# The context stream's layer computed in steps between the experts' matmuls, its weight chunks issued from GpSimd's queue

**Profile.** One profiled execution on the slowest core, in us unless ns is written; L12 is line 12 of the kernel. 1 busy time (PEld: TensorE's weight loads), 2 busy tenths in 40 slices (PEclk: granted clock), 3 DMA queues, 4 the chain that ended last, 5 costly groups with the idle time before them and its releaser, 6 DMA issues.

```text
span 1310.2 us, 11987 instructions
## 1 busy us (share of the span) xinstructions
PE 1181.6 (90%) x4999; PEld 683.9 (52%) x4999; DVE 306.2 (23%) x689; ACT 211.6 (16%) x400; POOL 17.9 (1%) x37
## 2 busy tenths in 40 slices
PE   6999999999998888887878878899999999989998
PEld 5846637887753333333333333366545654448857
DVE  3330127212450110010001100024122151243241
ACT  1212022003231110111001110120110240011140
POOL 3100000000000000000000000000000000000000
PEclk9999979999899999999999999999999999989979
DMA  9973466333376999999999999980100324201300
GB/s 299 254 258 128 151 252 239 104 110 112 132 313 279 429 426 429 426 429 427 428 429 427 428 427 427 419 296 1 62 1 1 128 75 183 86 17 57 129 1 33
DMA packets 66457, 302.94 MB, mean 231 GB/s; under 512 B 6174, under 2 KB 9058, under 8 KB 53858
## 3 DMA queue, kind: packets, MB, share of 16 engines
q1 hardware_dynamic: 64896, 299.98, 57.5%
q0 software_dynamic: 1200, 1.39, 1.1%
q10 hardware_dynamic: 306, 0.77, 0.2%
HBM read 301.09 MB, written 1.05 MB: 231 GB/s over the span
## 4 chain that ended last, share of the span: by engine, by line
PE 83%; issue 7%; ACT 4%; DVE 4%; DMA 1%; DVEq 0%; ACTq 0%; SPq 0%
PE bank L496 80%; PE bank L499 3%; ACT ar L1145 2%; DMA ring<-in_w_in_dram 1%; ACT ring L1145 1%; DVE ar L1409 1%; DVE sm L1632 1%; DVE ring L1409 0%; DVE rs L1433 0%; DVE ar L1417 0%; ACT ring L1244 0%; ACT L1244 0%; ACT H L1145 0%; DVE sm L1413 0%; DVE sm L1534 0%
## 5 line engine op out<-in xcount | busy, mean ns | idle before, releaser
L496 PE MATMUL bank<-ring,ar 128*64 128x512 f32 (+2 forms) x1688 | 373.8, 581 | 82.2 <-issue 75.7
L496 PEld LDWEIGHTS bank<-ring,ar 128*64 128x64 f32 (+1 forms) x1688 | 142.9, 138 | 293.2 <-issue 285.7
L496 PE MATMUL bank<-H,ring 128*128 128x256 f32 (+1 forms) x872 | 241.9, 438 | 7.3 <-DMA ring<-in_w_in_dram 3.6
L1145 ACT ACTIVATE ar<-bank 128x512 f32<-128x512 f32 (+3 forms) x172 | 98.0, 586 | 816.1 <-PE bank L496 765.4
L496 PEld LDWEIGHTS bank<-H,ring 128*128 128x128 f32 x872 | 166.4, 191 | 80.6 <-issue 58.4
L496 PE MATMUL bank<-ring,H 128*128 128x512 f32 (+1 forms) x512 | 178.2, 509 | 3.9 <-DVE H L1413 3.9
L496 PE MATMUL bank<-ar,ring 128*128 128x256 f32 (+1 forms) x512 | 140.9, 437 | 3.3 <-DVE ar L1609 1.3
L496 PEld LDWEIGHTS bank<-ring,H 128*128 128x128 f32 x512 | 98.7, 194 | 81.3 <-issue 73.3
L496 PEld LDWEIGHTS bank<-ar,ring 128*128 128x128 f32 x512 | 98.2, 193 | 45.3 <-issue 32.2
L1744 DVE COPY ar<-bank 128x512 f32 x32 | 22.1, 692 | 374.4 <-PE bank L499 374.4
L499 PE MATMUL bank<-c,ar 128*128 128x128 f32 (+1 forms) x440 | 66.6, 289 | 14.7 <-DMA ar<-in_x_dram 8.8
(11 more groups left out here) (187 smaller groups left out, 492.9 us busy)
## 6 DMA issues: line engine op xcount, KB each, us to landing
ring<-in_w_gate_dram SPq DMA_DIRECT2D x32, 2048.0 KB, 17.3
ring<-in_w_up_dram SPq DMA_DIRECT2D x32, 2048.0 KB, 21.8
ring<-in_w_down_dram SPq DMA_DIRECT2D x32, 2048.0 KB, 21.0
ring<-in_w_in_dram SPq DMA_DIRECT2D x16, 2048.0 KB, 18.0
ring<-in_w_mod_dram SPq DMA_DIRECT2D x12, 2048.0 KB, 8.0
ring<-in_w_out_dram SPq DMA_DIRECT2D x6, 2048.0 KB, 7.9
ring<-in_w_kv_x_dram SPq DMA_DIRECT2D x4, 2048.0 KB, 14.5
ring<-in_w_q_x_dram SPq DMA_DIRECT2D x2, 2048.0 KB, 10.6
```

The costliest lines, as they stand in the source:

```text
L496: last[0] = pe.matmul(o, lhsT, rhs, start=start, stop=stop)
L1145: act.activation(dst, src, func, **kw).then_inc(a_drained, 1)
```

**Starting point.**

- time, median of 3 runs: 1319.12 us (1309.93 to 1322.32)
- profiled execution, own time: 1311.99 us
- its span in the profile: 1310.2 us
- TensorE matmul busy: 1181.6 us, 90%
- VectorE, ScalarE busy: 306.2 us, 211.6 us
- HBM read: 301.09 MB
- mean granted TensorE clock: 0.976 of full speed

**Task.**

```
x = first_block(...)        # ends in a mixture of 32 experts: w_gate, w_up [1024 x 512], w_down [512 x 1024] each

def second_block(x, c, ctx, ...):
    xc = ctx
    for l in range(2):
        x, xc = _layer(x, xc, ..., ctx_out=(l < 1))
    return x

def _layer(x, xc, ...):
    h  = _rmsnorm(x, norm_g) * (1 + scale[:, None]) + shift[:, None]
    hc = _rmsnorm(xc, norm_g) * (1 + scale_c) + shift_c
    parts = _split_cols(h @ w_in)                    # 2816 columns: q k v z | u z | b c h z | u z
    if ctx_out: parts_c = _split_cols(hc @ w_in); kc_raw, vc_raw = parts_c[1], parts_c[2]
    else:       kc_raw, vc_raw = jnp.split(hc @ w_in[:, 256:512], 2, axis=-1)
    ... q, k: head norms, rope; o_att = silu(z) * attention(q, [kc, k], [vc, v])
    o_f, o_c, o_p = fourier, convolution and pooling branches
    x_new = x + gate[:, None] * (concat([o_f, o_att, o_c, o_p]) @ w_out)
    if ctx_out:
        ... the same for the context, attending to kc, vc alone
        xc = xc + gate_c * (concat([oc_f, oc_att, oc_c, oc_p]) @ w_out)
    return x_new, xc
```

**Modification.**

- The context's layer 0 becomes a list of 28 units (CX_UNITS) in 73 steps, most of four matmuls of 256 columns. plan_context spreads the steps over the 64 holes between the experts' groups: two per expert, one ahead of the transposes of gate and up, one ahead of the down product. ScalarE and VectorE do the context's drains, softmax and products after each expert's own.
- Experts' groups now use banks 0 to 4, the context's banks 5 to 7.
- The ring has five slots. Two buffers of 1 MB (cw) take the context's weights in 18 chunks, most of 256 columns. They are a second read of layer 0's w_in, w_out and constants and of 256 columns of layer 1's w_in. GpSimd's queue issues each as soon as the last reader of its buffer is complete.
- Behind the experts the second block computes the tokens alone, at 256 columns, and layer 1's context keys and values from a chunk of their own. Two heads' scores use the two halves of TensorE's rows, q and k are transposed in pairs, and score groups stand between the projections. Probabilities lie outside the ring.
- Expert 0's rows are gathered ahead of the routing weights' products and of layer 1's modulation.

```diff
-SLOTS = 6
+SLOTS = 5
...
+CX_UNITS = [(4, ("cxq",), "ca", None), (4, ("cxk",), "ca", None), (4, ("cxza",), "ca", None),
+            (4, ("cxzf",), "ca", None), (1, ("cxH", "cxHk"), "ca", ("cxk", 2)), (4, ("cxzc",), "ca", None),
+            (1, ("cxS0", "cxS2"), "ca", ("cxHk", 1)), (4, ("cxzp",), "ca", None),
+            (1, ("cxP0", "cxP2"), "ca", ("cxS2", 2)), (1, ("cxS1", "cxS3"), "ca", ("cxP2", 1)),
+            (4, ("cxuf",), "ca", None), (1, ("cxo0",), "cv", ("cxP2", 1)), (1, ("cxP1", "cxP3"), "ca", ("cxS3", 2)),
+            (1, ("cxB0",), "ca", ("cxuf", 1)), (1, ("cxB1",), "ca", None), (4, ("cxup",), "ca", None),
+            (1, ("cxyf",), "ca", ("cxB1", 1)), (1, ("cxo1",), "cv", ("cxP3", 1)), (1, ("cxwf",), "cv", ("cxyf", 1)),
+            (4, ("cxb",), "cv", None), (1, ("cxdT",), "ca", ("cxup", 1)), (4, ("cxc",), "ca", None),
+            (1, ("cxpl",), "cv", ("cxdT", 1)), (4, ("cxh",), "cv", None), (4, ("cxw0",), "cv", ("cxh", 1)),
+            (4, ("cxw1",), "cv", None), (4, ("cxw2",), "cv", None), (4, ("cxw3",), "cv", None)]
+
+
...
+def plan_context():
+
+    holes, phase, hole_of, steps, todo = [], {}, {}, [], list(CX_UNITS)
+    opened = []
+    total = sum(u[0] for u in CX_UNITS)
+    given, left = 0, todo[0][0]
+    for h in range(2 * NE):
+        here, ended = 0, []
+        while todo and 2 * NE * given < total * (h + 1):
+            n, names, who, after = todo[0]
+            if left == n:
+                if after and phase.get(after[0], NE) + after[1] > h // 2:
+                    break
+                if any(hole_of[o] == h for o in (opened + list(names))[-3 - len(names):][:len(names)] if o in hole_of):
+                    break
+                opened += names
+            left, here, given = left - 1, here + 1, given + 1
+            if left == 0:
+                ended += [(m, who) for m in names]
+                for m in names:
+                    phase[m], hole_of[m] = h // 2, h
+                todo.pop(0)
+                left = todo[0][0] if todo else 0
+        holes.append((here, ended))
+    assert not todo, todo
+    return holes, phase
+
+
+HOLES, PHASE = plan_context()
...
+    ORDER += [(f"GU{e}", "a")] + ([(f"YT{e - 1}", "v")] if e else []) + HOLES[2 * e][1]
+    ORDER += [(f"GT{e}", "v")] + HOLES[2 * e + 1][1] + [(f"Y{e}", "a")]
+ORDER += [("c1ss", "a"), (f"YT{NE - 1}", "v")]
+LAST_OF_EXPERTS = len(ORDER)
...
+def place_in_banks():
+
+    bank, before, last, at, cx = {}, {}, {}, 0, 0
+    first = INDEX["GU0"]
+    for n, (name, who) in enumerate(ORDER):
+        if who in ("ca", "cv"):
+            b, cx = 5 + cx % 3, cx + 1
+        else:
+            b, at = at % (5 if first <= n < LAST_OF_EXPERTS else 8), at + 1
+        bank[name], before[name] = b, last.get(b)
+        last[b] = name
+    return bank, before
...
+    context_loads, context_half = [], {}
+    for name, half, c0, last in (("q", 0, 0, "cxq"), ("kv", 1, 256, "cxk"), ("za", 0, 512, "cxza"),
+                                 ("zf", 1, 1024, "cxzf"), ("zc", 0, 2048, "cxzc"), ("zp", 1, 2560, "cxzp"),
+                                 ("uf", 0, 768, "cxuf"), ("dft", 1, None, "cxwf"), ("up", 0, 2304, "cxup"),
+                                 ("b", 0, 1280, "cxb"), ("pool", 1, None, "cxdT"), ("c", 0, 1536, "cxc"),
+                                 ("h", 1, 1792, "cxh")):
+        if name == "dft":
+            pieces = [(0, t["const2"][:, DFT0:POOL0]), (POOL0, rows(t["w_fourier_2"][0], 0, W2))]
+        elif name == "pool":
+            pieces = [(0, t["const2"][:, POOL0:ROPE0])]
+        else:
+            pieces = [(0, rows(w_in2[0], c0, W2))]
+        context_loads.append((f"cx_{name}", half, pieces, last))
+    for i in range(4):
+        context_loads.append((f"cx_w{i}", i % 2, [(0, rows(t["w_out_2"][0], W2 * i, W2))], f"cxw{i}"))
+    context_loads.append(("cx_k1", 0, [(0, rows(w_in2[1], 256, W2))], "cxk1"))
...
+        cw = sb("cw", [P, 2, 2048])
+        early = sb("early", [P, 2304])
+        rope = sb("rope", [P, 128])
...
+        def advance(stream, e):
+
+            while stream[0] is not None and stream[0] <= e:
+                stream[0] = next(stream[1], None)
...
+            half_occupant = {}
+            full(gp, "xs0")
+            for name, half, pieces, release in context_loads:
+                if half in half_occupant:
+                    full(gp, half_occupant[half])
+                for c0, src in pieces:
+                    if len(src.shape) == 3:
+                        k, m = src.shape[1], src.shape[2]
+                        dst = cw[:, half, c0:c0 + k * m].rearrange("p (k n) -> p k n", k=k)
+                        for k0 in range(0, k, 4):
+                            k1 = min(k, k0 + 4)
+                            gp.dma_start(dst[:, k0:k1], src[:, k0:k1]).then_inc(cw_loaded[half], 16)
+                    else:
+                        gp.dma_start(cw[:, half, c0:c0 + src.shape[1]], src).then_inc(cw_loaded[half], 16)
+                half_occupant[half] = release
...
+            def context():
+
+                def ends(name, n=0):
+                    filled(name)
+
+                def to_tokens_(name, w):
+                    b = group(name)
+                    for tt in range(TT):
+                        for k in range(KT):
+                            mm(b[:, tt * W2:tt * W2 + W2], H[:, 1, k, tt * P:tt * P + P], w[:, k, :],
+                               k == 0, k == KT - 1)
+                            if k % 4 == 3:
+                                if (tt, k) == (TT - 1, KT - 1):
+                                    filled(name)
+                                yield
+
+                def to_channels_(name, w, src, order=range(KT)):
+                    b = group(name)
+                    for m in range(2):
+                        for i, k in enumerate(order):
+                            mm(b[:, m * S:m * S + S], w[:, k, m * P:m * P + P], src[:, k], i == 0, i == KT - 1)
+                            if i % 4 == 3:
+                                if (m, i) == (1, KT - 1):
+                                    filled(name)
+                                yield
+
+                hc = H[:, 1]
+                pe.wait_ge(ctx_ready, 1)
+                yield from to_tokens_("cxq", half_weights(pe, "cx_q"))
+                yield from to_tokens_("cxk", half_weights(pe, "cx_kv"))
+                yield from to_channels_("cxza", half_weights(pe, "cx_za"), hc)
+                yield from to_channels_("cxzf", half_weights(pe, "cx_zf"), hc)
...
+                for i in range(4):
+                    yield from to_channels_(f"cxw{i}", half_weights(pe, f"cx_w{i}"), cxT)
+                pe.wait_ge(c1_ready, 1)
+                yield from to_tokens_("cxk1", half_weights(pe, "cx_k1"))
...
+                for _ in range(HOLES[2 * e][0]):
+                    next(context_steps)
                 turn_gate_up(e)
+                for _ in range(HOLES[2 * e + 1][0]):
+                    next(context_steps)
                 down(e)
...
+            b = group("c1ss")
+            for k in range(KT):
+                if k % 2 == 0:
+                    pe.wait_ge(c1_sq, k // 2 + 1)
+                mm(b[:, 0:S], ones, H[:, 1, k], k == 0, k == KT - 1)
+            filled()
...
+                def in_channels(name, w, m0=0):
 
                     b = group(f"{L}{name}")
+                    for m in range(2):
+                        for k in range(KT):
+                            mm(b[:, m * S:m * S + S], w[:, k, (m0 + m) * P:(m0 + m) * P + P], H[:, 0, k],
+                               k == 0, k == KT - 1)
+                    filled()
...
+                def scores(q, tt):
+
+                    n = 4 * q + 2 * tt
+                    b = [group(f"{L}xS{n}"), group(f"{L}xS{n + 1}")]
+                    for v in range(2):
+                        c = slice(64 * v, 64 * v + 64)
+                        mm(b[v][:, :], qT[c, q, tt * P:tt * P + P], kp[c, L, :])
+                    filled(f"{L}xS{n}", f"{L}xS{n + 1}")
+
+                emptied(pe, "cxHk1" if L == 0 else f"{L}Hk")
+                scores(0, 0)
+                in_channels("b", slot(f"{L}in2"), 2)
...
+                advance(stream, e)
                 take(f"Y{e}", yS)
...
+            rows(0)
             for tt in range(TT):
                 s1, s2 = sm[:, 478 + tt:479 + tt], sm[:, 480 + tt:481 + tt]
                 link(ts_(Pw[:, tt], iota, s1, w1_[:, tt:tt + 1], ALU.is_equal, ALU.mult))
                 link(ts_(ys[:, 0, 0:A], iota, s2, w2_[:, tt:tt + 1], ALU.is_equal, ALU.mult))
                 link(tt_(Pw[:, tt], Pw[:, tt], ys[:, 0, 0:A], ALU.add))
-            modulation(0)
             modulation(1)
```

More of the change, by code:

```diff
@@ L109 @@
[L109 to L117, removed]
@@ L180, in first_and_second_block @@
         landed[name] = count[n % SLOTS]
-    slow_slot = [place[name] for name, _, _ in after[3:6]]
+    slow_slot = [place[name] for name, _, _ in after[2:5]]
+    half_count = [0, 0]
```

(215 more changed lines are left out.)

793 lines of the change are left out of this document (415 added, 378 removed).

**Forecast.** Loads were taken to bound the experts' stage, with PE close behind, and PE the stretch behind it. -130 us behind the experts and +80 us among them made -50 us; it predicted 1266 us, 8 times in 10 between 1235 and 1310.

**Outcome.** Faster: a run takes 4.4% less time than it did.

The changed kernel takes 1256.91 us (median of 4 runs, 1256.14 to 1260.27) against 1315.4 us in the same comparison, a ratio of 0.9558 with a 95% interval of 0.9502 to 0.9613. The profiled execution took 1256.99 us, its span is 1255.2 us.

The account below looks back on a forecast made before the run.

Parts of the forecast that it names:

- +80 us among them: Experts' stage: added context steps and loads make it 80 us longer, bound by loads with PE close behind.
- What the change removes: Behind the experts: halved products save about 75 us, context inputs 35, attention 23, paired heads 10; about -130 after new work.
- 5 us of new waits: Behind the experts: perhaps 5 us of chains that fewer matmuls hide, counted against the saving.
- What bounds the experts' stage: Experts' stage: loads bound it, 540 us for all experts, with PE close behind and both engines nearly full.
- TensorE's need at 525 us: Experts' stage: PE needs some 390 + 125 + 10 us, the 125 from 60 four-product steps (106) and 13 small ones (19).
- The price of the loads: Experts' stage: 18.9 MB more in 1 KB rows, at an estimated 265 GB/s, cost 70 us more.
- Late chunks: Experts' stage: late 1 KB packets leave TensorE at a hole; 150 us more gives about 1340 us; slower by over 1%: 0.12.
- 10 us beyond the loads' price: Experts' stage: with both engines nearly full and five slots, neither hides the other's jitter; no separate size stated.

**Why the prediction was right, and where its steps were off.**

The forecast was 1266 us from a sum of -130 us behind the experts and +80 us among them; 1256.9 us was measured, with -130.9 and +70.1 us, and +5.8 us ahead of the experts that the forecast did not have. The sum of -50 gives 1269 us from the median of 1319.1 and 1262 from the profiled 1312.0; the forecast does not say how it came to 1266.

**Main cause.** The context's layer 0 left the stretch behind the experts, which fell from 452.9 to 322.0 us, and among the experts it cost 70.1 us only, because its products stand where TensorE had waited: PE busy in the experts' stage rose from 381.8 us of 461.4 to 498.2 us of 531.5, so its idle time there fell from 79.6 to 33.3 us.

**What the change removes (-130 us forecast, -130.9 measured).** Halving a product from 512 to 256 columns was priced by the records' busy time, 0.43 and 0.22 us, and the context's own products, attention and small branches were counted. This was right in sum: busy PE behind the experts fell by 131.5 us, from 434.95 to 303.44. One part can be read by itself: the attention scores against 64 rows took 18.4 us in 32 records before and 9.0 us in 32 records after, since two heads now use two halves of TensorE's rows at once. The forecast also allowed 5 us of new waits, for chains that fewer products no longer cover. That part missed: TensorE stands idle there for 18.6 us, where it was 18.0.

**What bounds the experts' stage (loads, with TensorE close behind).** Borne out from both sides. With a quarter of the steps' products, 59 us less of busy PE, the stage shortened by 16.1 us only, and TensorE's waits ahead of the experts' gate and up products grew from 12.6 to 45.2 us. With 13 context chunks cut to an eighth, 11.9 MB less or 28 us at 421 GB/s, it shortened by 37.6 us, to 493.9 us of which PE was busy 490.8. So TensorE alone would bound the stage at some 494 us, and the loads, with most of the steps' products gone, still held it at 515.4 us, 11.9 us of waits for late context chunks among them. The forecast put TensorE's need at 525 us, some 30 too high: 390 us for the experts alone, which had 381.8; 125 us for the added steps, where 490.8 - 381.8 = 109 us were added in that run; and 10 us of waits, of which 3 are left.

**The price of the loads (70 us forecast).** The forecast took rows of 1 KB as packets of 1 KB with a fixed cost each, and came to 265 GB/s. That step failed. The two queues on the page, before and then after (packets, MB, share of 16 engines' span):

```profile
q1 hardware_dynamic: 64896, 299.98, 57.5%
q0 software_dynamic: 1200, 1.39, 1.1%
...
q1 hardware_dynamic: 64896, 299.98, 61.3%
q0 software_dynamic: 6208, 20.20, 4.9%
```

GpSimd's queue, q0, added 5008 packets for 18.8 MB, 3.8 KB each, and the shares give it 0.049 x 1255.2 - 0.011 x 1310.2 = 47 us of all 16 engines, some 400 GB/s. The share of the other queue, q1, went from 57.5% of 1310.2 to 61.3% of 1255.2 us, 16 us more for the same bytes, so both together are about 63 us. That this is near 70 is luck: the queue's own price was 23 us too high, and the slowing of the other queue was no term. Nor are the 16 us firm: with the same loads and a quarter of the steps' products the other queue took 61.6% of 1235.9 us, 8 us more than before. The Trainium skill says in "DMA: Bandwidth & Descriptors", section "SWDGE vs HWDGE vs iDMA", that a packet is preferably at most 4096 bytes and may hold many descriptors; these 3.8 KB packets of 1 KB rows agree with that.

**Late chunks (no term of their own).** The forecast named them as the way to a slower kernel and left them out of the sum, unless a part of its 10 us beyond the loads' price, for engines that do not hide each other's jitter, stands for them. They cost time, though not enough to turn it: TensorE stood 6.2 and 11.4 us in front of the chunks for the context's b and c products. With only these two chunks cut to 128 KB the kernel took 1236.9 us, and the stage was 17.2 us shorter, of which the volume of 1.8 MB explains 4. So some 13 us are the price of lateness. The reason is seen in GpSimd's queue: while the ring loads, a 512 KB piece takes 10 to 13 us to land, and the second piece of a chunk is issued only 11 to 13 us after the first, so a chunk needs 22 to 24 us. The chunk of c can be asked for when b's product is complete, at 739.6 us, and is needed at 752.4 us, one small step later. The spacing is not all of it: with a larger descriptor reserve most pairs were issued 0.75 us apart, and their chunks still took 17 to 19 us. During a wait the granted clock fell, and the products behind it ran at half speed. Busy time by stretch of the changed kernel, for the 6.2 us wait and what follows, then for the 11.4 us wait:

```profile
701.64:707.66 6.02, 0.00 (x0) 0.00 (x0) 1.53 (x3) 0.23 (x1) 0.24 (x1) 0.74 1.02 421
707.66:711.40 3.74, 3.74 (x10) 2.55 (x10) 0.00 (x0) 0.00 (x0) 0.00 (x0) 0.50 1.02 429
711.40:722.00 10.60, 10.60 (x51) 3.51 (x51) 0.00 (x0) 0.65 (x2) 0.00 (x0) 1.00 0.83 317
...
752.35:763.75 11.40, 0.00 (x0) 0.00 (x1) 0.69 (x1) 0.05 (x1) 0.75 (x1) 0.65 1.01 420
763.75:770.20 6.45, 6.45 (x17) 5.16 (x18) 0.00 (x0) 0.00 (x0) 0.76 (x1) 0.56 0.76 310
770.20:780.00 9.80, 9.80 (x49) 4.31 (x49) 0.85 (x2) 0.98 (x2) 0.75 (x1) 1.00 0.50 153
```

The columns are the stretch, its length, busy PE, PEld, DVE, ACT and POOL, the granted clock, the DMA share and GB/s. While TensorE waits, the DMA engines still fill the ring; then it is full, no slot is freed, and their share drops to 0.76 and 0.50. During the two waits the share is still 1.02 and 1.01, so the time is lost behind it. That is how a wait of TensorE costs time in a stage that the loads bound. The clock of 0.50 is the lower of its two levels, 1.2 GHz; the first step behind the wait took 3.78 us instead of 1.89. The Trainium skill tells of two such states in "TensorE: Matmul & The Clock Gate", section "Part 1: The HAM clock gate (the "warmup" mystery)": the lower is the default, and activity releases the throttle. The trace agrees: the clock is 0.50 behind the first wait and 1.00 from 711.40 us on. The products right behind the two waits took 1.9 and 2.9 us more than at the full clock.

**Ahead of the experts (+5.8 us).** The forecast had no term here, and the smaller ring is not the cause: the kernel before with five slots started expert 0 at 394.2 us (395.9 with six) and took 1.0013 of the time, interval 0.9983 to 1.0043. Its experts' stage was 466.3 us, 4.9 longer in one profile, so a few of the 70.1 us may be the ring's; the changed kernel with six slots was not run. Most of the 5.8 us is visible near 60 us, where the gate product waits 2.7 us and then takes 4.77 us instead of 3.64 at a granted clock of 0.66. It waits for all the small constants, and GpSimd's queue, which has one more of them to load (the rope table), issues its last one at 55.4 us after 7.9 us of idle time; before, the last group of them went out by 48.5 us. With the larger descriptor reserve the last of them was issued by 33.3 us, and the gate product ran without that wait, in 3.64 us; but there TensorE waited 9.1 us for a ring chunk up to 25.3 us, and expert 0 started at 405.1 us. No run isolates the cause, and expert 0 started between 398.8 and 405.1 us in the kernels made from the changed one, so its exact size stays open.

**What to carry to other kernels.**

Work that depends on nothing nearby can be laid into the gaps of a stage that loads bound, but price it by both resources: here 116 us more of busy PE in the stage and some 54 to 63 us more of DMA time lengthened the stage by 70 us. When both come close to full, look at each buffer of the added stream for the time between its release and its next use. A chunk that needs 22 to 24 us and can be asked for only 13 to 17 us ahead of its reader, as the two late ones here, stops the whole fixed order, drains nothing from the ring, and so costs the loads as well.

**What the runs showed of the hardware that was not expected.**

- The spacing of GpSimd's large transfers depends on the reserve for its descriptors. With 1024 bytes the second 512 KB transfer was issued 11 to 13 us after the first while the ring was loading, some 0.3 us after the first had landed; with 2048 bytes most pairs were issued 0.75 us apart, though two chunks' pieces were still spaced by 12 and 17 us. The pairs issued together saved less than the spacing: 17 to 19 us for a chunk, against 22 to 24.
- A 512 KB transfer of GpSimd's queue took 4.1 us from issue to landing at best, issued at 395.0 us ahead of the experts' stage, and 10.2 to 12.6 us beside the experts' loads at full share. In 11.2 us, the median of the queue's context transfers, it moves at 47 GB/s, a ninth of the 421 GB/s that the engines moved in all: the two queues did not share them evenly.
